# Hybrid encoder trunk on eight cores: the output weights of layer 0 are loaded during the attention, in the place of the rotary tables

## The chip, the cores and the metric

The kernel runs on the 8 cores of one Trainium2 chip. Each core computes one of the 8 batch elements on its own; no core waits for another. The metric is the device time in microseconds (us) of the slowest core. Five engines of a core run their own instruction streams and meet at semaphores: PE (TensorE, matrix products), DVE (VectorE), ACT (ScalarE), POOL (GpSimd) and SP (SyncE, which here issues DMA transfers only). DMA transfers are issued from the streams of SP and POOL and are then carried out by 16 DMA engines.

## The reference

Two layers, each with a mixer, a cross-attention into 256 memory tokens and a feed-forward block, each wrapped in two norms. The change lies at the end of the mixer of layer 0:

```python
def gdn_mla_mixer(h, cos, sin, w_in, conv_w, a_log, dt_bias, o_norm,
                  q_norm, kv_norm, w_uq, w_ukv, w_out):
    ...
    qf = (rmsnorm(c_q, q_norm) @ w_uq).reshape(b_, t_, MLA_HEADS, MLA_NOPE + MLA_ROPE)
    q_nope, q_pe = qf[..., :MLA_NOPE], qf[..., MLA_NOPE:]
    ...
    q_pe = apply_rope(q_pe, cos[:, :, None, :], sin[:, :, None, :])
    k_pe = apply_rope(k_rope, cos, sin)
    out_b = mla_attention(q_nope, q_pe, k_nope, k_pe, v_b).reshape(b_, t_, MLA_VW)
    return jnp.concatenate([out_a, out_b], axis=-1) @ w_out

def reference(...):
    ...
        x = x + rmsnorm(y, g[1])
        h = rmsnorm(x, g[2])
        x = x + rmsnorm(memory_cross_attention(h, mem_n, xa_wq[layer], xa_wkv[layer],
                                               xa_wo[layer]), g[3])
```

`w_out` of layer 0 is the 1024 x 1024 matrix `e_w_out`, f32 in HBM, kept as bf16 in SBUF under the name `e_wout` (16 KB in each of 128 partitions, 2 MB in all).

## The kernel before

The program is ten stages one after the other: front, gdn (delta rule of layer 0), mla (attention of layer 0), out0 (output product of layer 0), xa0 (cross-attention), ffn0, lru, out1, xa1, ffn1. At the end of a stage each of the five engines drains and raises the semaphore `stage_end`; at the start of the next, each waits until all five have done so (`stage_end`, `stage_begin`, L302 to L309). So a stage's work, its transfers too, starts when the slowest engine of the stage before has finished. In a few places a transfer is issued a stage ahead, if its place in SBUF is free by then. Places are given by hand in `lay_out` (L104): a `Map` has a running address `top`, tiles that live at different times are put on the same address by setting `top` back.

The mla stage. POOL first issues the loads of `wuq` and `wukv` (L1490, L1492). PE makes the rotary parts of the queries in four blocks of 512 columns; DVE multiplies them by the tables `k.cos` and `k.sin` (L1684), POOL combines the products into `o1` and `o2` (L1498, L1500). This is the last use of the two tables, and the last thing that POOL does in the stage. When the fourth block is done, SP copies `o1` and `o2` into the four `qa` tiles with eight transfers of 128 KB within SBUF (L1476), waits until all eight have landed (L1479), and then reloads `x` with four transfers of 2 MB (L1482). Meanwhile PE makes the projections (PROJ, 48 of them), and then waits for the eight transfers (`qrope_in`) before the first product of the attention, `pe_top` of unit 0. The attention itself runs for 16 units and takes its weights and keys from SBUF only.

The out0 stage. SP loads the norm's `gain` (512 KB, L385), which DVE scales (L391). POOL issues two transfers for `e_wout` (L2673), then the four weights of the next stage: `xwk`, `xwqT`, `xwv`, `xwo` (L1761, 2 MB each). PE (`pe_out`, L431) waits for `wout_in`, that is for both `e_wout` transfers, and then makes 16 tiles of 128 rows with 16 products of 128x512 each, into two pairs of PSUM banks by turns. For each tile ACT sums the squares (L404) and makes the norm's factor (L406, L409), DVE scales the tile into one of two `tmp` buffers (L418) and frees the bank pair, POOL adds it to `x` (L425). DVE's scaling also waits for the `gain`.

Where the tiles lie: `e_wout` lies at `mix`, on `c_qnT` and `c_kvnT`, followed by the two `tmp` buffers (`e_tmp`) on `ka` and `cos`. `c_qnT`, `c_kvnT` and `ka` are read in the mla stage, and during its attention `PTm` and `rec` lie on the first 10 KB from `mix`, so `e_wout` has no free place there before the attention ends.

out1, the same product for layer 1, has its weights already loaded when it starts.

Of the kernel before, what the change touches and what calls it, by code (L numbers as in the profile page):

```python
# [6 lines left out]
F32 = mybir.dt.float32  # L7
# [8 lines left out]
D = 1024  # L16
# [87 lines left out]
def lay_out(nc, plan):  # L104
    k = K()
# [8 lines left out]
    m = Map(nc)  # L114
# [14 lines left out]
    mix = m.top  # L129
    k.c_qnT = m.tile("c_qnT", (2, T), BF16)  # L130
    k.c_kvnT = m.tile("c_kvnT", (2, T), BF16)
    k.ka = m.tile("ka", (T,), BF16)
    k.cos = m.tile("cos", (T,), F32)
    k.sin = m.tile("sin", (T,), F32)
    k.rank_cols = m.tile("rank_cols", (2, 2), F32)
    core = m.top
# [74 lines left out]
    m.top = mix  # L211
    k.PTm = [m.tile("PTm", (512,), BF16) for _ in range(8)]
    k.rec = m.tile("rec", (512,), F32)
    m.top = mix
    k.e_wout = m.tile("e_wout", (8, D), BF16)
    k.e_tmp = [m.tile("tmp", (D,), F32) for _ in range(2)]

    m.top = base
    k.x_tmp = [m.tile("tmp", (D,), F32) for _ in range(2)]
# [82 lines left out]
def stage_end(k, eng, who, st):  # L302
    eng.drain().then_inc(k.S("stage_end").sem, k.S("stage_end").up(who, st))  # L303


def stage_begin(k, eng, st):
    i = STAGES.index(st)
    if i > 0:
        eng.wait_ge(k.S("stage_end").sem, 5 * i)  # L309
# [148 lines left out]
def pool_out(k, st, tmp):  # L458
    for i, t in enumerate(range(16)):
        if st == "out0" and t % 4 == 0:  # L460
            k.nc.gpsimd.wait_ge(k.S("x_in").sem, 64)
        pool_post(k, st, i, t, tmp)
# [1024 lines left out]
def pool_mla(k):  # L1487
    pool, S, d = k.nc.gpsimd, k.S, k.dram
    stage_begin(k, pool, "mla")
    pool.dma_start(out=k.wuq, in_=d["w_uq"].rearrange("(kc kp) n -> kp kc n", kp=128)).then_inc(  # L1490
        S("wu_in").sem, S("wu_in").up("uq", by=16))
    pool.dma_start(out=k.wukv, in_=d["w_ukv"].rearrange("(kc kp) n -> kp kc n", kp=128)).then_inc(  # L1492
        S("wu_in").sem, S("wu_in").up("ukv", by=16))
    q = S("pool_qrope")
    for tb in range(4):
        tbs = slice(tb * 512, (tb + 1) * 512)
        pool.wait_ge(S("dve_qrope").sem, S("dve_qrope").at(tb, 1))
        pool.tensor_tensor(out=k.o1[:, tbs], in0=k.rot[0], in1=k.rot[1], op=ALU.subtract).then_inc(q.sem, q.up(tb, 0))  # L1498
        pool.wait_ge(S("dve_qrope").sem, S("dve_qrope").at(tb, 3))
        pool.tensor_tensor(out=k.o2[:, tbs], in0=k.rot[2], in1=k.rot[3], op=ALU.add).then_inc(q.sem, q.up(tb, 1))  # L1500
    stage_end(k, pool, "pool", "mla")


# [248 lines left out]
def pool_xa_weights(k, l):  # L1752

    pool, S, d = k.nc.gpsimd, k.S, k.dram
    kv = d["xa_wkv"][l].rearrange("(kc kp) n -> kp kc n", kp=128)
    for name, t, src in (("xwk", k.xwk, kv[:, :, 0:D]),
                         ("xwqT", k.xwqT, d["xa_wqT"][l].rearrange("(c p) n -> p c n", p=128)),
                         ("xwv", k.xwv, kv[:, :, D:2 * D]),
                         ("xwo", k.xwo, d["xa_wo"][l].rearrange("(c p) n -> p c n", p=128))):
        s = S(name + "_in")  # L1760
        pool.dma_start(out=t, in_=src).then_inc(s.sem, s.up(l, by=16))  # L1761
# [904 lines left out]
def pool_mixout(k, l):  # L2666
    pool, S, d = k.nc.gpsimd, k.S, k.dram
    st = "out%d" % l
    stage_begin(k, pool, st)
    if l == 0:  # L2670
        w_o = d["e_w_out"][0].rearrange("(kc kp) n -> kp kc n", kp=128)
        for q in range(2):
            pool.dma_start(out=k.e_wout[:, 4 * q:4 * q + 4, :], in_=w_o[:, 4 * q:4 * q + 4, :]).then_inc(  # L2673
                S("wout_in").sem, S("wout_in").up(st if q else (st, 0), by=16))
    pool_xa_weights(k, l)
    pool_out(k, st, k.e_tmp if l == 0 else k.o_tmp)
    stage_end(k, pool, "pool", st)
# [75 lines left out]
def pool_program(k):  # L2753
    pool_front(k)
    pool_gdn(k)
    pool_mla(k)
    pool_mixout(k, 0)
    pool_xa(k, 0)
    pool_ffn(k, 0)
    pool_lru(k)  # L2760
    pool_mixout(k, 1)
    pool_xa(k, 1)
    pool_ffn(k, 1)
# [15 lines left out]
def build(plan):  # L2779
    nc = bass.Bass("TRN2", target_bir_lowering=False)  # L2780
    k = lay_out(nc, plan)
    pe_program(k)
    act_program(k)
    dve_program(k)
    pool_program(k)
    sp_program(k)
    return nc, k.S.counted()
# [69 lines left out]
```

## Time and profile before

| | us |
|---|---|
| median of 3 runs | 2741.34 |
| lowest of the runs | 2738.25 |
| the profiled execution, its own time | 2741.77 |
| the profiled execution, its span (core 6) | 2740.2 |
| spans of the eight cores | 2720.4 to 2740.2 |

The span runs from the first to the last instruction that the profiler recorded on the core; the execution's own time is measured around it. All rows below are of core 6 unless another is named. A timeline's row gives the start in us, the duration in us, engine, line, operation, output and inputs, and in square brackets how long the engine was idle before it and what ended that. SPq and POOLq are the instruction queues of SP and POOL; a row of a DMA under them is its issue, not the transfer. PEclk is the share of TensorE's full clock that was granted: 1.00 is 2.4 GHz, 0.50 is 1.2 GHz.

### The profile page before, as it was taken

To read this page: it belongs to the slowest core of one execution; us is meant where nothing else is said; L and a number is where in the kernel's file an instruction comes from. 1 tells how busy PE (TensorE), PEld (TensorE's weight loads), DVE (VectorE), ACT (ScalarE), POOL (GpSimd) and SP (SyncE) were. 2 spreads that over 40 slices of the span, in tenths; PEclk is the share of its full clock that TensorE was granted. 3 is DMA by queue.
4 is the path that set the end of the run, shared out by engine and by line. 5 is a ranking of instruction groups with operands and counts; after the bars stand their busy time and mean duration, and the time that the engine had idled before them with its cause. 6 is when DMAs were issued, how large, how long until landed. Compare 5 with 4: busy or idle time off the path is not lost.

```text
span 2740.1 us, 34874 instructions; the slowest of 8 cores (2720.4 to 2740.2 us)
## 1 busy us (share of the span) xinstructions
PE 2170.2 (79%) x11852; PEld 1080.9 (39%) x11852; DVE 1119.6 (41%) x1439; ACT 1101.4 (40%) x1994; POOL 724.3 (26%) x634
## 2 busy tenths in 40 slices
PE   2678466648888658899999995676486889999998
PEld 1333265533333234444444442232134444444443
DVE  4464566655444144642221212576524662222111
ACT  2443377744334344752122113575534663122111
POOL 2232245530000230430130013366550331031002
PEclk9887667778988779999999997888698999999999
DMA  9132212214000730416403402233270405522421
GB/s 196 12 35 20 42 27 37 32 26 138 1 1 1 119 81 9 74 26 116 78 1 58 76 6 35 32 53 39 43 132 30 81 1 95 94 59 57 75 41 62
DMA packets 90850, 146.86 MB, mean 54 GB/s; under 512 B 31965, under 2 KB 55517, under 8 KB 85047
## 3 DMA queue, kind: packets, MB, share of 16 engines
q0 software_dynamic: 73280, 98.59, 23.0%
q1 hardware_dynamic: 17399, 46.05, 6.3%
q8 instruction: 100, 1.64, 0.2%
q14 instruction: 71, 0.58, 0.1%
HBM read 233.71 MB, written 8.45 MB: 88 GB/s over the span
## 4 chain that ended last, share of the span: by engine, by line
PE 64%; DVE 12%; ACT 8%; issue 7%; DMA 4%; POOL 3%; POOLq 1%; DVEq 0%; SPq 0%; ACTq 0%
PE ps L293 59%; DVE xc_g L853 2%; POOL A L2362 1%; PE ps L1627 1%; PE ps L886 1%; DMA gR_x<-gates 1%; PE ps L1628 1%; ACT PT L1979 1%; DVE tops L1710 1%; DVE xc L2652 1%; DMA qkvT<-positions 1%; DVE xc L2621 1%; DMA e_wout<-e_w_out 1%; POOLq L303 1%; PE ps L2191 0%
## 5 line engine op out<-in xcount | busy, mean ns | idle before, releaser
L293 PE MATMUL ps<-hT,wgu 128*128 128x512 bf16 x2816 | 610.1, 380 | 6.2 <-ACT hT L2254 5.2
L293 PEld LDWEIGHTS ps<-hT,wgu 128*128 128x128 bf16 x2816 | 275.7, 98 | 340.0 <-issue 9.7
L425 POOL TENSOR_TENSOR x<-x,tmp 128x1024 f32<-128x1024 f32 x96 | 236.3, 2462 | 349.7 <-DVE tmp L418 349.7
L2304 DVE TENSOR_TENSOR actT<-tmp,ps 128x512 bf16<-128x512 f32 x176 | 121.1, 688 | 484.5 <-PE ps L293 479.8
L293 PE MATMUL ps<-wout,actT 128*128 128x512 bf16 x1408 | 306.8, 379 | 4.0 <-DVE actT L2304 4.0
L2271 ACT ACTIVATE tmp<-ps 128x512 f32<-128x512 f32 x176 | 105.1, 597 | 471.0 <-PE ps L293 471.0
L418 DVE SCALAR_TENSOR_TENSOR tmp<-ps,rs,gain 128x1024 f32<-128x1024 f32 x64 | 82.2, 1284 | 356.8 <-ACT rs L409 351.5
L404 ACT ACTIVATE junk<-ps 128x1024 bf16<-128x1024 f32 x64 | 65.5, 1024 | 355.7 <-PE ps L293 355.7
L293 PEld LDWEIGHTS ps<-wout,actT 128*128 128x128 bf16 x1408 | 136.9, 98 | 167.7 <-issue 5.8
L2132 POOL DMA_DIRECT2D wgu<-ffn_w_in x44 | 25.2, 574 | 510.1 <-PE ps L293 510.1
L293 PE MATMUL ps<-VW,PT 128*128 128x512 bf16 x512 | 115.6, 379 | 33.9 <-ACT PT L1979 29.9
L1668 ACT ACTIVATE PTm<-ps 128x512 bf16<-128x512 f32 (+3 forms) x160 | 84.5, 533 | 124.7 <-PE ps L293 123.9
L293 PE MATMUL ps<-M,xhT 128*128 128x512 bf16 x512 | 120.7, 391 | 11.6 <-ACT xhT L2012 11.6
L1710 DVE TENSOR_REDUCE tops<-ps 128x1 f32<-128x1024 f32 (+4 forms) x96 | 85.6, 911 | 100.1 <-PE ps L293 99.6
L853 DVE SCALAR_TENSOR_TENSOR xc_g<-ps,conv_cols,xc_g 128x1023 f32<-128x1023 f32 (+2 forms) x72 | 92.1, 1280 | 38.8 <-ACT xc_g L739 33.5
L293 PE MATMUL ps<-hT_f,wsl_g 128*128 128x512 bf16 x384 | 99.9, 422 | 2.2 <-DVE xc_g L860 2.2
L1774 POOL TENSOR_SCALAR rs<-ss 128x1 f32<-128x1 f32 x32 | 7.0, 218 | 320.9 <-ACT junk L1992 320.9
L293 PE MATMUL ps<-hT,wx 128*128 128x512 bf16 x256 | 69.2, 433 | 23.3 <-ACT hT L2569 23.3
L293 PEld LDWEIGHTS ps<-VW,PT 128*128 128x128 bf16 x512 | 47.8, 97 | 91.5 <-issue 38.5
L293 PEld LDWEIGHTS ps<-M,xhT 128*128 128x128 bf16 x512 | 50.3, 100 | 71.8 <-issue 20.2
L2097 DVE SCALAR_TENSOR_TENSOR tmp<-ps,rs,gain 128x1024 f32<-128x1024 f32 x32 | 41.1, 1284 | 89.2 <-POOL rs L1777 89.2
L2673 POOL DMA_DIRECT2D e_wout<-e_w_out x2 | 1.6, 777 | 286.3 <-SPq L303 286.3
(322 smaller groups left out, 3840.2 us busy)
## 6 DMA issues: line engine op xcount, KB each, us to landing
wgu<-ffn_w_in POOLq DMA_DIRECT2D x44, 1024.0 KB, 8.4
xs_f<-x SPq DMA_DIRECT2D x16, 512.0 KB, 11.6
gR_x<-gates SPq DMA_DIRECT2D x32, 256.0 KB, 6.7
x<-x SPq DMA_DIRECT2D x4, 2048.0 KB, 20.3
y<-x SPq DMA_DIRECT2D x16, 512.0 KB, 2.6
gain<-norm_gains SPq DMA_DIRECT2D x12, 512.0 KB, 5.9
wsl_g<-e_w_in POOLq DMA_DIRECT2D x24, 256.0 KB, 5.5
wout<-ffn_w_out POOLq DMA_DIRECT2D x2, 2816.0 KB, 30.9
```

The lines of the kernel that those rows point to most:

```text
L293: ins = pe.matmul(out, a, b, start=(i == 0), stop=(i == len(pairs) - 1))
L303: eng.drain().then_inc(k.S("stage_end").sem, k.S("stage_end").up(who, st))
L404: act.activation(out=k.junk, in_=py, func=AF.Square, accum_out=k.ss2[:, t:t + 1]).then_inc(q.sem, q.up(st, t))
L418: dve.scalar_tensor_tensor(out=tmp[i % 2], in0=py, scalar=k.rs2[:, t:t + 1], in1=k.gain, op0=ALU.mult, op1=ALU.mult).then_inc(S("dve_post" ...
L425: pool.tensor_tensor(out=k.x[:, t, :], in0=k.x[:, t, :], in1=tmp[i % 2], op=ALU.add).then_inc(S("pool_x").sem, S("pool_x").up(st, t))
L853: dve.scalar_tensor_tensor(out=xc[:, sh:], in0=X[:, 0:1024 - sh], scalar=w[:, c, 3 - sh:4 - sh], in1=xc[:, sh:], op0=ALU.mult, op1=ALU.add ...
L886: ins = pe.matmul(out[:, h, :], lhs[:, h, :], rhs[:, h, :], start=True, stop=True)
L1668: act.activation(out=k.PTm[n % 8][:, 0:w], in_=bank(k, 4 + n % 2)[:, 0:w], func=AF.Exp, scale=192.0 ** -0.5).then_inc(S("act_exp").sem, S( ...
L1710: dve.tensor_reduce(out=k.tops[:, place, j:j + 1], in_=bank(k, top_bank(u, what), 2)[:, 0:c1 - c0], axis=AX.X, op=ALU.max).then_inc(S("dve ...
L2097: dve.scalar_tensor_tensor(out=k.x_tmp[t % 2], in0=bank(k, 4 + 2 * (t % 2), 2), scalar=k.rs2[:, t:t + 1], in1=k.gain2, op0=ALU.mult, op1=A ...
L2271: act.activation(out=k.sgate[n % 2], in_=bank(k, (n % 2) * 2), func=AF.Silu).then_inc(S("ffn_silu").sem, S("ffn_silu").up(l, hf, fc, tb))
L2304: dve.tensor_tensor(out=k.actT[:, fc, tb * 512:(tb + 1) * 512], in0=k.sgate[n % 2], in1=bank(k, (n % 2) * 2 + 1), op=ALU.mult).then_inc(ac ...
```

## The change

`e_wout` moves to the address of `k.cos` and `k.sin` (8 KB each in a partition, together exactly its 16 KB). Its two transfers are issued by POOL at the end of the mla stage's program, behind the last combination of the rotary parts, instead of at the start of out0. By then POOL has waited for DVE's last product with the tables. The two `tmp` buffers of out0 move: one behind `PTm` and `rec` in the old region, one to `core`, where the attention's weights were. What is computed, and in which order each engine computes it, stays.

```diff
@@ lay_out
     k.ka = m.tile("ka", (T,), BF16)
+    cossin = (m.top + 63) // 64 * 64
     k.cos = m.tile("cos", (T,), F32)
     k.sin = m.tile("sin", (T,), F32)
@@ lay_out
     k.PTm = [m.tile("PTm", (512,), BF16) for _ in range(8)]
     k.rec = m.tile("rec", (512,), F32)
-    m.top = mix
+
+    m.top = cossin
     k.e_wout = m.tile("e_wout", (8, D), BF16)
-    k.e_tmp = [m.tile("tmp", (D,), F32) for _ in range(2)]
+    m.top = mix + 10752
+    k.e_tmp = [m.tile("tmp", (D,), F32)]
+    m.top = core
+    k.e_tmp.append(m.tile("tmp", (D,), F32))
@@ pool_mla
         pool.tensor_tensor(out=k.o2[:, tbs], in0=k.rot[2], in1=k.rot[3], op=ALU.add).then_inc(q.sem, q.up(tb, 1))
+
+    w_o = d["e_w_out"][0].rearrange("(kc kp) n -> kp kc n", kp=128)
+    for h in range(2):
+        pool.dma_start(out=k.e_wout[:, 4 * h:4 * h + 4, :], in_=w_o[:, 4 * h:4 * h + 4, :]).then_inc(
+            S("wout_in").sem, S("wout_in").up("out0" if h else ("out0", 0), by=16))
     stage_end(k, pool, "pool", "mla")
@@ pool_mixout
     stage_begin(k, pool, st)
-    if l == 0:
-        w_o = d["e_w_out"][0].rearrange("(kc kp) n -> kp kc n", kp=128)
-        for q in range(2):
-            pool.dma_start(out=k.e_wout[:, 4 * q:4 * q + 4, :], in_=w_o[:, 4 * q:4 * q + 4, :]).then_inc(
-                S("wout_in").sem, S("wout_in").up(st if q else (st, 0), by=16))
     pool_xa_weights(k, l)
```

POOL's instructions at the border of mla and out0 before (o_q is `o1`/`o2`; the wait for `stage_end` is the start of out0):

```order
L1498 TENSOR_TENSOR o_q_180<-rot_q_176,rot_q_177 128x512 [waits dve_qrope]
L1500 TENSOR_TENSOR o_q_181<-rot_q_178,rot_q_179 128x512 [waits dve_qrope]
L2673 DMA e_wout_191<-e_w_out 128x4x1024 [waits stage_end]
L2673 DMA e_wout_191<-e_w_out 128x4x1024
L1761 DMA xwk_220<-xa_wkv 128x8x1024
L1761 DMA xwqT_221<-xa_wqT 128x8x1024
```

Here the two `e_wout` transfers stand behind the wait for the end of the stage, and ahead of the weights of xa0. The same place in the changed kernel (its line numbers are 5 to 10 higher):

```order
L1503 TENSOR_TENSOR o_q_180<-rot_q_176,rot_q_177 128x512 [waits dve_qrope]
L1505 TENSOR_TENSOR o_q_181<-rot_q_178,rot_q_179 128x512 [waits dve_qrope]
L1509 DMA e_wout_191<-e_w_out 128x4x1024 x2
L1771 DMA xwk_220<-xa_wkv 128x8x1024 [waits stage_end]
L1771 DMA xwqT_221<-xa_wqT 128x8x1024
```

The two transfers now follow the last combination with no wait between, and the wait for `stage_end` sits on `xwk`. No other engine's instructions change place.

## Rows read from the trace of the kernel before

**Rows 1.** The page: span of the profiled core and of all cores.
```profile
span 2740.2 us, 34874 instructions; the slowest of 8 cores (2720.4 to 2740.2 us)
```
**Rows 2.** Chain that ended last, in order of time: start us, us, what.
```profile
914.63 17.36 DMA e_wout<-e_w_out
932.12 37.97 PE ps L293 x160
...
995.19 2.94 POOLq L303
...
1018.27 9.17 PE ps L293 x64
```
**Rows 3.** Timeline from the end of mla into out0.
```profile
912.54 0.69 DVE L1742 TENSOR_TENSOR mixT<-ps,rec 128x512 bf16<-128x512 f32 x1 [17.17 <-ACT rec L1658]
913.35 0.35 SPq L385 DMA_DIRECT2D gain<-norm_gains  x1
913.83 1.55 POOL L2673 DMA_DIRECT2D e_wout<-e_w_out  x2 [287.00 <-DVEq L303]
915.36 0.91 POOL L1761 DMA_DIRECT2D xwk<-xa_wkv  x1
...
919.32 0.69 DVE L391 TENSOR_SCALAR gain<-gain 128x1024 f32<-128x1024 f32 x1 [6.09 <-DMA gain<-norm_gains]
...
932.12 45.08 PE L293 MATMUL ps<-e_wout,mixT 128*128 128x512 bf16 x192 [21.16 <-DMA e_wout<-e_w_out]
...
940.09 1.28 DVE L418 SCALAR_TENSOR_TENSOR tmp<-ps,rs,gain 128x1024 f32<-128x1024 f32 x1 [20.08 <-ACT rs L409]
```
**Rows 4.** Windows there: us, engines' busy time, PEclk, DMA share, GB/s.
```profile
911.00:914.00 3.00, 0.00 (x0) 0.00 (x0) 0.69 (x1) 1.23 (x2) 0.17 (x1) 0.87 0.00 0
914.00:932.00 18.00, 0.00 (x0) 0.00 (x0) 0.69 (x1) 0.00 (x0) 4.90 (x6) 0.50 0.94 150
...
937.00:938.00 1.00, 1.00 (x5) 0.39 (x4) 0.00 (x0) 0.00 (x0) 0.00 (x0) 0.95 0.99 145
```
**Rows 5.** Timeline at the start of out1.
```profile
1986.36 9.75 PE L293 MATMUL ps<-hT,mT 128*128 128x512 bf16 x32 [18.87 <-SPq L303]
1986.72 0.94 POOL L1761 DMA_DIRECT2D xwk<-xa_wkv  x1 [4.20 <-SPq L303]
```
**Rows 6.** Timeline of the mla stage, from the last rotary combination to the first attention product.
```profile
625.57 1.26 POOL L1500 TENSOR_TENSOR o_q<-rot_q,rot_q 128x512 bf16<-128x512 f32 x1
...
626.91 5.02 SPq L1476 DMA_DIRECT2D qa<-o_q  x8
...
633.72 5.96 SPq L1482 DMA_DIRECT2D x<-x  x4
...
647.27 0.22 PE L293 MATMUL ps<-kn,mixT 128*128 128x128 bf16 x1 [1.16 <-DVE Vm L1688]
```
**Rows 7.** DMA issues of the run: KB each, median us from issue to landing.
```profile
xs_f<-x SPq DMA_DIRECT2D x16, 512.0 KB, 11.9
...
y<-x SPq DMA_DIRECT2D x16, 512.0 KB, 2.6
...
qa<-o_q SPq DMA_DIRECT2D x8, 128.0 KB, 2.3
...
wab<-e_w_in POOLq DMA_DIRECT2D x1, 16.0 KB, 50.0
```
**Rows 8.** Tiles e_wout (first) and gain (second): landing times.
```profile
DMA to landing us min/median/max: 11.9/14.7/17.4
DMA to landing us min/median/max: 3.6/5.2/7.8
```
**Rows 9.** DMA issues from 900 to 1000 us.
```profile
xwk<-xa_wkv POOLq DMA_DIRECT2D x1, 2048.0 KB, 30.0
```
**Rows 10.** Tile e_wout on core 2 (first) and core 5 (second): PE's wait for it.
```profile
  PE ps L293: 18.9, 1
  PE ps L293: 22.7, 1
```

## The prediction, on record before the changed kernel ran

> **What bounds the kernel now.** I read the page first for the span [rows 1], then the chain of work that ended last in order of time. Nearly all of it is PE's products; the reader is to look for the places where it leaves PE. One of the longest lies between the attention and the output product of layer 0: the chain stands on the transfer of `e_wout` for 17.36 us, and PE goes on at 932.12 [rows 2]. The timeline of that place says why [rows 3]. DVE's last instruction of mla starts at 912.54 and takes 0.69, so the stage is over at 913.23; SP is released at 913.35, POOL issues both `e_wout` transfers from 913.83, and PE's first product starts at 932.12 after 21.16 us of idleness which the landing of `e_wout` ended. No other wait of PE's stands there: its only two are the stage's end and `wout_in`.
>
> Then I asked the windows for the clock [rows 4]. In 911 to 914 the mean is 0.87, so it fell from 1.00 to 0.50 about 0.8 us before 914 (0.13 x 3 us / 0.5), near 913.2; it is 0.50 through the wait, and 0.95 in 937 to 938: it rose near 937.1, some 5 us after PE began. The first tile of out0 is made at half clock.
>
> **The change, part by part.**
>
> *The wait that goes.* Where would PE start if `e_wout` lay there? out1 is the same product with its weights already loaded: PE starts at 1986.36, POOL's first issue is recorded at 1986.72, 0.36 us later [rows 5]. Put beside POOL's release in out0 this gives 913.83 - 0.36 = 913.47. So PE's start moves by 932.12 - 913.47 = 18.65 us.
>
> *What is late next.* After PE come ACT's sum and DVE's first scaling, which began at 940.09, 7.97 us after PE [rows 3]. With the same half clock it would begin at 913.47 + 7.97 = 921.44. It also needs the `gain`, whose load SP issues as before; its scaling ended at 919.32 + 0.69 = 920.01 [rows 3]. So 1.4 us are left and the whole 18.65 stay. Two bounds hang on this. If PE started at full clock (its pause would now be some 2.5 us, and the clock fell just at 913.2), tile 0 would be ready sooner, but the gain caps what that gives at 1.4 us: upper bound 20.1. If the gain came late, that costs. Its twelve loads landed within 3.6 to 7.8 us [rows 8]; here 5.9 or so. At 7.8 it would be ready near 921.9, a loss of 0.5. The far bound is that it moves as slowly as the first half of `e_wout`, 11.9 us: scaled at about 926.0, a loss of 4.6. I take 0, since what it runs beside (a POOL load that starts half a microsecond after it) is there in both kernels.
>
> *The transfers where they are put.* POOL's last combination ends at 625.57 + 1.26 = 626.83 [rows 6]. The two issues took 1.55 us there [rows 3] and will take that here; behind them POOL has only its stage end, which nobody needs for another 285 us. That is no cost. But SP issues its eight `qa` transfers from 626.91 on, and has seen them land by 633.72 [rows 6]; PE waits for them. Its first attention product starts at 647.27, and what it waited for last was DVE's copy of V, not `qa` [rows 6]. So `qa` may come 647.27 - 633.72 = 13.5 us later at no cost. Both are now on the DMA engines at once. If they share evenly, `qa`'s 6.8 us become 13.6 and end at 640.5: free. The lower bound of the cost is 0. The upper one: all of `e_wout` goes first. From issue to its last landing took 932.0 - 913.83 = 18.2 us [rows 2, 3]; 626.83 + 18.2 + 6.8 = 651.8, which is 4.5 us after 647.27. The nearest row to choose by is an SP load among POOL loads: `xs_f` in the front stage lands in 11.9 us, `y`, of the same size with nothing beside it but its own kind, in 2.6 [rows 7]. That is 4.6 times as long. `qa`'s 2.3 us would become 10.6, and SP's issues end at 626.91 + 5.02 = 631.93; 642.5 is before 647.27. I take 0.
>
> The Trainium skill bears on this choice: "DMA: Bandwidth & Descriptors", section "Queues, rings and completion order", says that each DMA engine goes round between the queues that have work, a packet at a time. By that rule `qa` is not put behind `e_wout`, and the even share with its 640.5 is the right case; by strict order of issue the sum would be 4.5 us worse. No row of this trace has just this pair side by side.
>
> *Work behind it.* SP's reload of `x` starts when `qa` has landed, and so later, by up to 18 us. It is first read by POOL after DVE's first scaling, near 921: covered by more than 200 us. The loads of the weights of xa0 are issued 1.5 us earlier and no longer queue behind `e_wout`. `xwk` was issued at 915.36 and landed 30.0 us later, at 945.4 [rows 3, 9]; its first product starts at 1018.27 [rows 2], which moves to 999.6. It stays covered by over 50 us. So the start of xa0 and all behind it move up by what out0 moves. The moved `tmp` buffers have the same size and the same users: 0.
>
> *The sum.* 18.65 + 0 + 0. The profiled execution took 2741.77 (1.6 more than its span of 2740.2), so 2723.1. The median of the runs shown, 2741.34, is 0.4 below that execution: 2722.7. The time is that of the slowest core. On the other cores PE's wait for `e_wout` is between 18.9 and 22.7 us [rows 10], core 6 having 21.16, so each gains between 16 and 20; which core is slowest may change, and the result with it by a microsecond or two.
>
> **The rivals.**
>
> *The gain or `qa` takes over part of the wait.* For it: 1.4 us of room for the gain, 13.5 for `qa`, and new traffic beside `qa`. Against it: the shares above. With `qa` at its upper bound the sum is 2722.7 + 4.5 = 2727.2; with the gain at its bound 2727.3; with both 2731.8.
>
> *`qa` is stuck, and the kernel is slower.* In the front stage a POOL load of 16 KB (`wab`) took 50.0 us to land, behind larger ones [rows 7]. If `qa` met the same, its last transfer would land at 631.9 + 50.0 = 681.9, the attention would start 34.6 us late, and the time would be 2722.7 + 34.6 = 2757.3. It costs anything from a landing after 647.3, and makes the kernel slower from one after 665.9. Against it: `wab` stood behind loads of its own queue, while `qa` is on SP's; `xs_f` shows what another queue does to SP's loads.
>
> *Nothing is won.* The wait comes back further down, since something in xa0 or out0 ends last anyway, or PE's start hangs on something other than `e_wout`: 2741.3. Against it: PE's wait names `e_wout` on cores 2, 5 and 6 alike [rows 3, 10], `xwk` has 50 us of room, and out1 starts at once without the load.
>
> **How the numbers follow.** Forecast 0.81; the partial take-over 0.12; nothing won 0.04; slower by a stuck `qa` 0.03. The forecast's own spread: 1.4 us for a clock that stays up, 2 for the cores, and some 3 as between the lowest run shown (2738.25) and the median, together 2722.7 less 8, at the low end about 2714. The high end takes in the partial take-over with both bounds: 2732. A measurement of this kernel can tell about 2% from no change, some 55 us; a gain of 18.65 is 0.7%. So within 2% has 0.97, faster by more has 0.01, and slower by more (a `qa` still later than in the rival) 0.02.
>
> **What would show it.** Right: POOL issues `e_wout` near 627; PE's first attention product stays near 647 and is still released by DVE's copy of V; PE's first product of out0 starts about 0.2 us after the mla stage ends, at half clock for some 5 us; DVE's first scaling there waits for ACT and not for the gain; out0's length from PE's start to its end stays; xa0's first product on `xwk` still waits for ACT. Wrong: the first attention product waits for `qa`; DVE's scaling is released by the gain; PE in out0 waits for anything but the stage's end; the products of the attention take longer, which no term above allows for.

## The result, and the profile after

The changed kernel takes 2721.1 us (median of 5 runs) against 2744.8 for the kernel before beside it: a ratio of 0.9915, 95% interval 0.9899 to 0.9932, which is 18.7 to 27.7 us less. Two more measurements of the same kernel gave 0.9929 (0.9917 to 0.9942) and 0.9928 (0.9909 to 0.9947), some 19.5 us. Two of the five runs of each kernel were slow as a whole (2785.95 and 2975.57 us after, 2962.75 and 2972.59 before), and the ratio leaves them out; the others have means of 2718.6 and 2741.5. The forecast was 2722.7, a gain of 18.65.

The rows of after that answer to those of before. The page, the span of the slowest core (now core 2) and of all [rows 1]:

```profile
span 2719.8 us, 34688 instructions; the slowest of 8 cores (2699.1 to 2719.8 us)
```

The timeline of core 2 from the end of mla into out0 [rows 3] (start, duration, engine, line, operation; in brackets the idle time before it and its releaser; line numbers are up to 10 higher than before):

```profile
908.61 0.69 DVE L1752 TENSOR_TENSOR mixT<-ps,rec 128x512 bf16<-128x512 f32 x1 [16.37 <-ACT rec L1668]
909.42 0.35 SPq L390 DMA_DIRECT2D gain<-norm_gains  x1
909.60 7.07 PE L298 MATMUL ps<-e_wout,mixT 128*128 128x512 bf16 x31 [2.56 <-DVEq L308]
...
913.31 1.02 ACT L409 ACTIVATE junk<-ps 128x1024 bf16<-128x1024 f32 x1 [4.80 <-PE ps L298]
...
914.81 0.20 ACT L414 ACTIVATE rs<-rs 128x1 f32<-128x1 f32 x1
916.68 0.69 DVE L396 TENSOR_SCALAR gain<-gain 128x1024 f32<-128x1024 f32 x1 [7.39 <-DMA gain<-norm_gains]
...
917.56 2.48 DVE L423 SCALAR_TENSOR_TENSOR tmp<-ps,rs,gain 128x1024 f32<-128x1024 f32 x2 [0.18 <-DVE gain L396]
...
918.99 16.35 PE L298 MATMUL ps<-e_wout,mixT 128*128 128x512 bf16 x72 [2.33 <-DVE tmp L423]
```

PE's wait for `e_wout` is gone: it begins 0.30 us after DVE's last instruction of mla, idle for 2.56 us in place of 21.16, and DVE's stage end released it. A new wait stands in its place on this core. ACT had the norm's factor ready at 914.81 + 0.20 = 915.01; DVE scaled at 917.56, because the `gain` landed only at 916.68 less a little. PE then stood still for 2.33 us. The windows show why the factor was so early [rows 4] (us, the engines' busy times, PEclk, DMA share, GB/s):

```profile
908.00:909.00 1.00, 0.00 (x0) 0.00 (x0) 0.39 (x1) 0.50 (x1) 0.00 (x0) 1.00 0.00 0
909.00:910.00 1.00, 0.40 (x2) 0.22 (x3) 0.30 (x1) 0.00 (x0) 0.11 (x1) 1.00 0.00 0
910.00:914.00 4.00, 3.95 (x19) 1.85 (x19) 0.00 (x0) 0.69 (x1) 3.41 (x4) 1.00 0.49 90
```

The clock stays at 1.00 through the pause and after it. That is so on some cores and not on others: the products of out0 by tile `e_wout`, first on core 0, then on core 2 (min/median/max ns), and the windows of core 0:

```profile
L298 PE MATMUL ps<-e_wout,mixT x256: 376/379/634, 908.6 to 967.0; 128*128 128x512 bf16 x128
L298 PE MATMUL ps<-e_wout,mixT x251: 376/379/379, 909.6 to 968.8; 128*128 128x512 bf16 x126
```
```profile
909.00:910.00 1.00, 1.00 (x4) 0.34 (x3) 0.00 (x0) 0.00 (x0) 1.00 (x2) 0.64 0.00 0
910.00:911.00 1.00, 1.00 (x4) 0.43 (x3) 0.00 (x0) 0.00 (x0) 1.00 (x2) 0.50 0.00 0
...
912.00:913.00 1.00, 1.00 (x4) 0.40 (x3) 0.00 (x0) 0.00 (x0) 0.39 (x1) 0.65 0.55 205
```

PE's first product on core 0 starts at 908.6. The granted clock there falls to 0.50 (1.2 GHz) near 909.3 and is back at 1.00 near 912.7: the products of 634 ns lie in that stretch. Core 1 is alike. On cores 5 and 7 the clock fell 0.3 us before PE's start and was back 3.1 us after it; on cores 2, 3, 4 and 6 it stayed up. Before, it was at half on every core from the wait on, until 2.6 to 5.7 us after PE's start.

The mla stage of core 2 [rows 6], and its DMA issues from 595 to 700 us (KB each, median us to landing) [rows 7]:

```profile
622.75 1.55 POOL L1509 DMA_DIRECT2D e_wout<-e_w_out  x2
622.88 5.14 SPq L1481 DMA_DIRECT2D qa<-o_q  x8
...
637.44 7.64 SPq L1487 DMA_DIRECT2D x<-x  x4
...
642.86 0.22 PE L298 MATMUL ps<-kn,mixT 128*128 128x128 bf16 x1 [1.16 <-DVE Vm L1698]
```
```profile
x<-x SPq DMA_DIRECT2D x4, 2048.0 KB, 20.8
e_wout<-e_w_out POOLq DMA_DIRECT2D x2, 1024.0 KB, 17.2
qa<-o_q SPq DMA_DIRECT2D x8, 128.0 KB, 9.2
```

A `qa` transfer now takes 9.2 us in place of 2.3, and all eight have landed 14.6 us after SP's first issue in place of 6.8. The first attention product is still released by DVE's copy of V, with the same 1.16 us of idleness: 5.4 us of the room are left, on the other cores 3.7 to 7.7.

To see where the time went on all cores, and not on the slowest alone, this table gives for each profiled run the means over the eight cores, worked out from their timelines. "PE" is from the end of mla (DVE's last normalisation) to PE's first product of out0; "out0" from the end of mla to SP's `memt` load, which opens xa0; "to the end" from the end of mla to the end of the span; "qa" the time from SP's first `qa` issue to its first `x` load, least and most of the cores. Ratios are to the kernel before, with their intervals.

| run | ratio | PE | out0 | to the end | qa |
|---|---|---|---|---|---|
| before | | 18.2 | 83.7 | 1825.4 | 6.7 to 6.8 |
| after | 0.9915 (0.9899, 0.9932) | 0.3 | 65.3 | 1807.5 | 12.7 to 15.5 |
| x1, after again | 0.9929 (0.9917, 0.9942) | 0.3 | 65.2 | 1808.6 | 12.2 to 15.7 |
| x2, behind qa | 0.9930 (0.9917, 0.9942) | 0.3 | 65.2 | 1807.3 | 6.7 to 6.9 |
| x3, gain early | 0.9931 (0.9918, 0.9943) | 0.3 | 64.5 | 1807.6 | 12.3 to 15.4 |
| x4, more beside qa | 0.9922 (0.9909, 0.9934) | 0.3 | 65.3 | 1807.6 | 12.8 to 14.0 |
| x5, places only | 0.9995 (0.9985, 1.0006) | 17.9 | 83.6 | 1825.0 | 6.7 to 6.8 |
| x6, half | 0.9978 (0.9968, 0.9989) | 12.6 | 78.2 | 1820.8 | 12.1 to 13.9 |
| x7, late | 0.9936 (0.9923, 0.9948) | 0.4 | 65.3 | 1807.5 | 6.7 to 6.8 |
| x8, gain and mem early | 0.9911 (0.9897, 0.9924) | 0.3 | | 1801.4 | 12.6 to 14.1 |
| x9, after again | 0.9928 (0.9909, 0.9947) | 0.3 | 65.0 | 1808.8 | 12.5 to 15.9 |
| x10, x8 again | 0.9905 (0.9891, 0.9919) | 0.3 | | 1800.8 | 12.7 to 15.2 |

out0 lost 18.4 us, 17.9 of them in PE's start. What follows it did not change. (x8 and x10 load `memt` at the start of out0, which leaves their "out0" empty.)

### The profile page after: what moved, and what is told of

It is laid out like the page before. It is cut to its first block, busy times and chain, and to the rows that moved or that the text cites. A ratio compares the mean times of both kernels' runs of the same rounds, so it can differ in the third digit from the quotient of the medians.

```text
span 2719.8 us, 34688 instructions; the slowest of 8 cores (2699.1 to 2719.8 us)
## 1 busy us (share of the span) xinstructions
PE 2152.8 (79%) x11666; PEld 1080.0 (40%) x11852; DVE 1119.4 (41%) x1439; ACT 1101.2 (40%) x1994; POOL 723.7 (27%) x634
## 4 chain that ended last, share of the span: by engine, by line
PE 64%; DVE 12%; ACT 8%; issue 8%; POOL 3%; DMA 3%; POOLq 1%; DVEq 0%; SPq 0%; ACTq 0%
PE ps L298 59%; DVE xc_g L858 2%; POOL A L2372 1%; PE ps L1638 1%; ACT PT L1989 1%; PE ps L1637 1%; PE ps L891 1%; DVE tops L1720 1%; DVE xc L2662 1%; DMA gR_x<-gates 1%; DVE xc L2631 1%; DMA qkvT<-positions 1%; POOLq L308 1%; ACT Pb_y L1180 1%; ACT Qb_y L1189 1%
## 5 line engine op out<-in xcount | busy, mean ns | idle before, releaser
L409 ACT ACTIVATE junk<-ps 128x1024 bf16<-128x1024 f32 x64 | 65.5, 1023 | 337.0 <-PE ps L298 337.0
L298 PE MATMUL ps<-M,xhT 128*128 128x512 bf16 x494 | 117.1, 391 | 12.5 <-ACT xhT L2022 11.6
## 6 DMA issues: line engine op xcount, KB each, us to landing
x<-x SPq DMA_DIRECT2D x4, 2048.0 KB, 20.8
```

Source lines behind the costliest of these rows:

```text
L298: ins = pe.matmul(out, a, b, start=(i == 0), stop=(i == len(pairs) - 1))
L409: act.activation(out=k.junk, in_=py, func=AF.Square, accum_out=k.ss2[:, t:t + 1]).then_inc(q.sem, q.up(st, t))
```

## The experiments

**x1: the changed kernel again.**

> The changed kernel once more. Theory: the change takes 18 to 20 us out of the stretch from SP's gain load to SP's memt load (83.6 us on the mean of the cores before, 65.2 after) and nothing anywhere else; what the first measurement showed beyond that (some 4 us) is the scatter of the front and gdn stages between executions. Then the ratio lies between 0.990 and 0.995, the stretch is again 64 to 66 us on every core, and the start of mla (587 to 600 us before, 583 to 595 after) lies anywhere in that band. Rival (the change also shortens the stages ahead of it, by its new places): the start of mla is again below 596 on every core and its mean again 2 us below the 592.9 of before.

Ratio 0.9929; out0 65.2 us on the mean (64.6 to 65.3). The start of mla, taken as SP's first mask load, lay between 585.7 and 593.4, its mean 589.5; before it was 585.9 to 599.1 with 591.6 (not the 592.9 that the expectation has). So the early start came again, as the rival had it, and the profiles alone don't settle it: the two kernels without the early load have means of 591.6 (before) and 593.0 (x5, with the new places), the ten profiles with it 587.7 to 592.2. The spans of the cores in all the executions that the ratios go by do. Their mean is 17.9 us below that of the kernel before in x1 and 17.1 in x9 (standard errors 0.7 and 1.2), and 0.6 (1.0) in x5. PE's start alone accounts for 17.9, so next to nothing is left for the stages ahead, and I take the early start as scatter. In x4 it is 19.9 (0.7), which stays unexplained.

**x2: the loads behind qa.**

> POOL waits until the eight qa transfers have landed, and only then issues the two loads. Theory (the DMA engines share themselves out between qa and e_wout, and the 13 us of room hide it): qa's eight transfers again land within 6.7 us instead of 13 to 15, the first attention product comes as long after SP's first qa issue as with the change (18.5 to 20.5 us), and the time is that of the changed kernel within 2 us. Rival (the loads beside qa cost time at the start of the attention, or make POOL's stage end or the projections late): the kernel is faster than the changed one by 3 us or more.

```diff
+    pool.wait_ge(S("qrope_in").sem, S("qrope_in").at(3, 1))
     w_o = d["e_w_out"][0].rearrange("(kc kp) n -> kp kc n", kp=128)
```

The DMA issues of its slowest core from 600 to 700 us:

```profile
x<-x SPq DMA_DIRECT2D x4, 2048.0 KB, 30.6
e_wout<-e_w_out POOLq DMA_DIRECT2D x2, 1024.0 KB, 26.3
qa<-o_q SPq DMA_DIRECT2D x8, 128.0 KB, 2.3
```

`qa` is back at 2.3 us and lands within 6.9; the first attention product comes 18.7 to 20.5 us after SP's first issue, as with the change (18.7 to 20.4). Ratio 0.9930. So the loads beside `qa` cost nothing that the time shows, and nothing at the start of the attention. Now `e_wout` and `x` delay each other, 26.3 and 30.6 us in place of 17.2 and 20.8, and nobody waits for them either.

**x3: the gain early.**

> SP issues out0's gain load behind the reload of x in mla instead of at the start of out0. Theory (the gain is now what ends last ahead of DVE's first scaling, but only on cores whose clock stays up): DVE scales the gain right at the start of out0; on cores with full clock the first scaling of a tile comes about 2 us sooner (5.5 us after PE's start instead of 8.0), on cores at half clock nothing changes (8.0); the stretch from the end of mla to SP's memt load is 0 to 2.5 us shorter and the time 0 to 2.5 us less than the changed kernel's. Rival (the gain's load beside xwk decides on every core): all cores gain 2 us or more.

```diff
             S("x_in").sem, S("x_in").up(q, by=16))
+    sp_gain(k, "out0", d["norm_gains"][0, 1, :])
     stage_end(k, sp, "sp", "mla")
@@ sp_mixout
-    if l == 0:
-        sp_gain(k, "out0", k.dram["norm_gains"][0, 1, :])
```

The timeline of its core 6, where the clock stayed up:

```profile
902.68 0.69 DVE L1753 TENSOR_TENSOR mixT<-ps,rec 128x512 bf16<-128x512 f32 x1 [16.38 <-ACT rec L1669]
...
903.65 0.69 DVE L396 TENSOR_SCALAR gain<-gain 128x1024 f32<-128x1024 f32 x1 [0.28 <-SPq L308]
903.67 7.55 PE L298 MATMUL ps<-e_wout,mixT 128*128 128x512 bf16 x33 [2.56 <-SPq L308]
...
909.20 1.28 DVE L423 SCALAR_TENSOR_TENSOR tmp<-ps,rs,gain 128x1024 f32<-128x1024 f32 x1 [4.86 <-ACT rs L414]
```

DVE scales the gain as the stage opens, and its first tile waits for ACT, 5.53 us after PE's start. The four cores with full clock all have 5.5, and out0 of 63.8; the four with a stretch at half clock 6.9 to 7.0, not the 8.0 of the expectation, and 65.2 to 65.3. So in the run after the gain had cost up to 2.4 us on cores with full clock (core 2: 7.96 from PE's start) and nothing on the others. The ratio, 0.9931, doesn't show it: 0.8 us on the mean of the cores is below what it resolves.

**x4: more traffic beside qa.**

> POOL issues three of the four loads of x (6 MB) right behind e_wout, so that qa meets four times the traffic in POOL's queue, and for longer; SP loads the first quarter behind qa as before. Theory (the DMA engines go round between SP's queue and POOL's, so qa gets its share whatever stands behind e_wout): qa's last landing is again 13 to 16 us after its first issue and the attention starts on time; the time is the changed kernel's within 2 us. Rival (a transfer waits for all that was issued before it): e_wout's 18 us and most of x's transfers, which took 27 us for four quarters, go first; qa lands 35 us or more after its first issue, the attention starts 15 us late or more, and the kernel is that much slower than the changed one.

The cut leaves out the waits that follow from it: those for `x_in` count one quarter, and POOL also waits for the three on `x_in2`.

```diff
-    for q in range(4):
+    for q in range(1):
         sp.dma_start(out=k.x[:, q * 4:(q + 1) * 4, :], ...)
@@ pool_mla, behind e_wout
+    for q in range(1, 4):
+        pool.dma_start(out=k.x[:, q * 4:(q + 1) * 4, :], in_=xv[:, q * 4:(q + 1) * 4, :]).then_inc(
+            S("x_in2").sem, S("x_in2").up(q, by=16))
```

DMA issues of its slowest core, core 1, from 600 to 700 us, and SP's timeline there:

```profile
x<-x POOLq DMA_DIRECT2D x3, 2048.0 KB, 35.4
...
e_wout<-e_w_out POOLq DMA_DIRECT2D x2, 1024.0 KB, 16.0
...
x<-x SPq DMA_DIRECT2D x1, 2048.0 KB, 18.1
...
qa<-o_q SPq DMA_DIRECT2D x8, 128.0 KB, 8.4
```
```profile
620.08 5.17 SPq L1482 DMA_DIRECT2D qa<-o_q  x8
633.80 0.40 SPq L1488 DMA_DIRECT2D x<-x  x1
```

With 8 MB of writes in POOL's queue in place of 2, `qa` takes as long as with the change: 8.4 us each, 13.7 in all, 12.8 to 14.0 on all cores. What is queued behind `e_wout` makes no difference to it. Nor does `qa` wait for all that was issued before it: it has landed by 633.8 here, and the second `e_wout` load lands at 640.1. The rival would have had 35 us and a late attention; it falls.

**x5: the places only.**

> e_wout and the two tmp buffers lie at their new places, but the two loads are issued at the start of out0, as before. Theory (only the moment of the load matters): PE starts out0 16 to 20 us after the end of mla as before, the stretch from the end of mla to SP's memt load is 82 to 86 us, and the time is that of the kernel before within 3 us (ratio 0.999 to 1.001). [...]

Against the changed kernel:

```diff
@@ pool_mla
-    w_o = d["e_w_out"][0].rearrange("(kc kp) n -> kp kc n", kp=128)
-    for h in range(2):
-        pool.dma_start(out=k.e_wout[:, 4 * h:4 * h + 4, :], ...)
@@ pool_mixout
+    if l == 0:
+        w_o = d["e_w_out"][0].rearrange("(kc kp) n -> kp kc n", kp=128)
+        for q in range(2):
+            pool.dma_start(out=k.e_wout[:, 4 * q:4 * q + 4, :], ...)
```

PE's first product of out0 on its slowest core:

```profile
935.04 10.14 PE L298 MATMUL ps<-e_wout,mixT 128*128 128x512 bf16 x39 [21.84 <-DMA e_wout<-e_w_out]
```

The wait is back in full, and the ratio is 0.9995 (0.9985 to 1.0006). From PE's start to xa0 it takes 83.65 - 17.89 = 65.8 us, before 83.72 - 18.17 = 65.5; had the places themselves helped, that stretch would be shorter. The new places are worth nothing by themselves that this can tell.

**x6: half of it.**

> One of the two 1 MB loads is issued in mla, the other at the start of out0. Theory (PE waits for a transfer whose length goes by its bytes and a fixed part): the half that is left lands 10 to 12 us after its issue, as the first half did before; PE starts out0 10.5 to 13 us after the end of mla, and the kernel keeps about 6 to 8 us of the 18.5. Rival (PE's wait is bound by something that the size doesn't change, as the issue and the way to HBM): PE starts 16 us or more after the end of mla, and nearly nothing is kept.

```diff
@@ pool_mla
-    for h in range(2):
-        pool.dma_start(out=k.e_wout[:, 4 * h:4 * h + 4, :], ...)
+    pool.dma_start(out=k.e_wout[:, 0:4, :], in_=w_o[:, 0:4, :]).then_inc(...)
@@ pool_mixout
+    if l == 0:
+        pool.dma_start(out=k.e_wout[:, 4:8, :], in_=w_o[:, 4:8, :]).then_inc(...)
```

POOL's issue and PE's start on its slowest core, core 4:

```profile
911.82 0.74 POOL L2681 DMA_DIRECT2D e_wout<-e_w_out  x1 [286.63 <-DVEq L308]
...
924.92 7.39 PE L298 MATMUL ps<-e_wout,mixT 128*128 128x512 bf16 x25 [15.96 <-DMA e_wout<-e_w_out]
```

Here the half that is left keeps PE waiting to 13.1 us after its issue. Over the cores PE starts 11.1 to 14.3 us after the end of mla, mean 12.6; expected were 10.5 to 13, and four cores lie above that. Half of the bytes take away 18.2 - 12.6 = 5.6 us, less than a third of the wait: a bit less than the 6 to 8 expected, and far from the rival's nothing. The ratio, 0.9978, is 3.0 to 8.8 us.

**x7: late.**

> POOL issues the two loads only when unit 14 of the 16 of the attention is done, some 17 us before the end of mla, and so far behind qa and x. Theory (all that matters is that the loads have landed when mla ends; alone they take 15.7 to 18.9 us): PE starts out0 0.3 to 3 us after the end of mla, and the time is the changed kernel's plus 0 to 3 us; the attention's last unit is not slower for the traffic. Rival (the loads disturb the engines that work from SBUF): mla's length from SP's mask load to its end, 311 to 316 us, grows by more than 2 us on the mean of the cores.

```diff
+    pool.wait_ge(S("dve_oT").sem, S("dve_oT").at(14))
     w_o = d["e_w_out"][0].rearrange("(kc kp) n -> kp kc n", kp=128)
```

Its core 0, where the loads came latest: timeline, and landing times of tile `e_wout`.

```profile
907.65 0.69 DVE L1753 TENSOR_TENSOR mixT<-ps,rec 128x512 bf16<-128x512 f32 x1 [17.11 <-ACT rec L1669]
908.94 0.35 SPq L390 DMA_DIRECT2D gain<-norm_gains  x1
909.12 6.11 PE L298 MATMUL ps<-e_wout,mixT 128*128 128x512 bf16 x14 [3.04 <-POOLq L308]
```
```profile
DMA to landing us min/median/max: 10.6/13.7/16.8
```

Loads that are issued some 17 us ahead are in time on seven cores, where PE starts after 0.3 us. On core 0 the second load lands 0.3 us after the end of mla, and PE starts after 0.8. mla takes 312.6 us on the mean, 313.6 with the change, 312.8 before: the traffic in the last unit costs the engines nothing that shows. The ratio is 0.9936.

**x8 and x10: the gain and the memory early.**

> On top of the gain's early load, SP loads memt and gmem of layer 0 at the start of out0 rather than at the start of xa0 (the first tmp buffer moves on by 1536 bytes to make room). Theory (xa0's start waits for memt, 5.0 to 8.6 us from SP's issue to ACT's first use, and the chain through ACT behind it moves up as it stands): ACT begins on memt within 0.5 us of the start of xa0, its copies for the first product come 13.0 us behind that as before, so the kernel is 4.5 to 8 us faster than the changed one with the gain's early load: ratio to the kernel before 0.990 to 0.9915. Rival (ACT's sums over x or the weights of xa0 then end last, or the two loads beside xwk slow it): less than 2 us is won.

```diff
-    m.top = mix + 10752
+    m.top = mix + 12288
     k.e_tmp = [m.tile("tmp", (D,), F32)]
@@ sp_mla
+    sp_gain(k, "out0", d["norm_gains"][0, 1, :])
@@ sp_mixout
     stage_begin(k, k.nc.sync, st)
     if l == 0:
-        sp_gain(k, "out0", k.dram["norm_gains"][0, 1, :])
+        sp_mem(k, 0)
@@ sp_xa (sp_mem: the loads of memt and gmem, as they stood here)
+    if l:
+        sp_mem(k, l)
```

x8 gave 0.9911, and 1801.4 us to the end where x3 has 1807.6. Its interval still met that of the changed kernel, so both ran once more on one chip, as x9 and x10:

> The changed kernel a third time, on the chip on which the next kernel runs. Theory (18.5 us out of out0, scatter of the stages ahead of it on top): ratio to the kernel before 0.992 to 0.994, and on the mean of the cores 1807 to 1809 us from the end of mla to the end of the span.

> The kernel of x8 once more (gain, memt and gmem of layer 0 loaded early), beside the changed kernel. Theory: the memory's load leaves the chain of xa0's start, so that the mean of the cores from the end of mla to the end of the span is again 5 to 7 us below the changed kernel's on the same chip, and its time 5 to 7 us lower, up to the scatter of some 3 us of the stages ahead. Rival (what x8 showed was scatter of later stages): that stretch is within 2 us of the changed kernel's.

The start of xa0 in x9 (slowest core, core 4), by the timelines of SP and ACT, then in x10 (core 0):

```profile
975.57 0.37 SPq L1807 DMA_DIRECT2D memt<-mem  x1
...
982.94 1.06 ACT L1958 ACTIVATE junk<-memt 128x1024 bf16<-128x1024 f32 x1 [11.79 <-DMA memt<-mem]
...
995.89 1.91 ACT L1968 COPY tmp<-ps 128x1024 bf16<-128x1024 bf16 x2
```
```profile
975.30 0.34 SPq L390 DMA_DIRECT2D gain<-norm_gains  x1
...
975.43 1.06 ACT L1965 ACTIVATE junk<-memt 128x1024 bf16<-128x1024 f32 x1 [4.55 <-POOLq L308]
...
988.38 1.90 ACT L1975 COPY tmp<-ps 128x1024 bf16<-128x1024 bf16 x2
```

ACT's first use of `memt` came 7.37 us after SP's load in x9 and comes at once in x10; its copies follow 12.95 us later in both. So the chain moves up as it stands. To the end it takes 1800.8 us in x10 and 1808.8 in x9: 8.0 less on the mean of the cores, more than the 5 to 7 expected; x10 has the gain early too. Between x8 and x3, which differ by the memory (and the place of one `tmp` buffer), it is 6.1. The ratio is 0.9905 (0.9891 to 0.9919). The intervals of the two kernels still touch, but x9 and x10 ran on the same chip, and there the mean span of the cores over all the executions that the ratios go by is 8.7 us less (standard error 1.6). So traces and spans show that it beats the changed kernel, and both and the times that it beats the kernel before.

## Why the prediction was right

**The wait that goes.** 18.65 was forecast for core 6 by putting out1's start in its place. PE starts 0.3 us after the end of mla on every core; before it was 16.6 to 20.4, mean 18.2. That is 17.9 on the mean, and 18.9 - 0.3 = 18.6 on core 6. x5, which gives the wait back, gives the time back. This one term is the change. (The prediction reads the chain as nearly all PE's products; the page puts 64% of it on PE. The place that it picked, and its price, don't rest on that.)

**What is late next.** The forecast had tile 0 at half clock for some 5 us, DVE's first scaling 7.97 us after PE, and 1.4 us of room for the gain. The path was right for half of the cores only, and the stretch too long there: on cores 0, 1, 5 and 7 the scaling did wait for ACT, but the clock was back 3.1 to 4.1 us after PE's start, and the scaling came 7.0 to 7.2 us after it. On the others the clock stayed up; ACT was ready sooner and on cores 2, 4 and 6 DVE's scaling was released by the gain. The text had counted that as a sign that it was wrong. It had also bounded it, in that the gain caps what a full clock brings: not sooner than 920.01 - 913.23 = 6.8 us after the end of mla. That cap was taken from core 6's gain and does not hold: on core 3 the gain was early, ACT released the scaling, and it came 5.8 us after. Core 2, at full clock and held by the gain, has by chance the same 7.96 us from PE to DVE's scaling as core 6 had before at half clock. x3 parts the two: 5.5 us at full clock without the gain's wait, 7.0 with the stretch at half. On the mean these errors nearly cancel: from PE's start to xa0 it takes 65.0 us, before 65.5.

**qa.** That it costs nothing was right, and so was the total: an even share would stretch 6.8 us to 13.6; measured were 12.7 to 15.5. From `xs_f` a single transfer was put at 10.6 us; the slowest core has 9.2. But the total is not made up as the forecast had it. The two queues on core 2 (q0 is POOL's, q1 SP's: packets, MB, share of the 16 engines' time), first from 627 to 631 us, then from 631 to 636:

```profile
q0 software_dynamic: 263, 0.54, 87.5%
q1 hardware_dynamic: 80, 0.25, 17.0%
```
```profile
q0 software_dynamic: 295, 0.57, 60.3%
q1 hardware_dynamic: 289, 0.79, 49.5%
```

No packet of `qa` moved in the 4.3 us after its first issue (before, the first moved after 1.2 us); in the next 4 us POOL's queue had most of the time; then the two shared it about evenly until `qa` had nearly landed. On all cores of this run the second `qa` transfer landed 3.1 to 3.8 us behind the first, and most of the later ones some 0.9 us apart; alone it is 0.6 from each to the next. So that the even share over the whole time gives the right total is partly luck, and why SP's queue got so little at first is open. The rule of the Trainium skill that the prediction weighed ("DMA: Bandwidth & Descriptors", "Queues, rings and completion order"), that each DMA engine goes round between the queues with work, agrees with the last 5 us here (60.3 and 49.5%) and does not by itself explain the 4 before (87.5 and 17.0%). That `qa` is not put behind all of `e_wout` is shown: on core 2 it had landed at 637.4 and the second `e_wout` load at 644.3, and x4's longer queue changes nothing. The rival of a stuck `qa` falls with it. The room was 13.5 us on core 6 (11.8 to 13.7 on the cores) and 6 to 9 of it are used, so x2, which frees them, wins nothing.

**The work behind.** xa0 and all after it moved up as it stood: "to the end" less "out0" is 1825.4 - 83.7 = 1741.7 before and 1807.5 - 65.3 = 1742.2 after. xa0's first product on `xwk` still waits for ACT on every core.

**The size.** The first measurement, 23 us, is some 4 more than the term; the later ones, 19.4 and 19.7, are not. That the median of 2721.1 lies within 1.6 us of the forecast is partly luck too: the mean in the ratio, 2718.6, is 4.1 below it. In the profiled executions the slowest core left gdn at 599.1 before (core 6) and 593.3 after (core 2), 5.8 us earlier, while the mean of the cores differs by 2.0. As the time is that of the slowest core, this scatter goes into it. The forecast had allowed 2 us for the cores.

**Left open.** Whether the clock holds over the 2.6 us pause was not steered by any run; it fell differently on the same core from run to run. Over the nine profiles with both loads ahead of out0 it held on 23 of 72 cores; the four of eight in the run after are more than usual.

## What to carry to other kernels

A weight load at the head of a stage, with nothing else for PE to do, cost its whole flight here, 18 us, and moving it into a stage that hardly uses the DMA engines was worth just that, as some place was free by then: ask which tile has died. Before the move, look for the small transfers that it will run beside, and compare their stretched time (here twice) with the time to their first use. Look also at when the stage's end is needed: POOL's waited for its loads here (below). After the move, the next load at the head of the stage is the one to move: the gain gave up to 2.4 us on the cores that it held, `memt` 6 to 8.

## What the runs showed of the hardware

In the run after, PE's pause of 2.56 us at the end of the attention left the granted clock at 1.00 (2.4 GHz) on cores 2, 3, 4 and 6. On cores 5 and 7 it fell to 0.50 at 0.3 us before the pause ended, on 0 and 1 only 0.7 us after. The stretch at half clock in the first tile costs 7.0 - 5.5 = 1.5 us (x3).

POOL's drain, the end of its stage, lasted here until the loads that POOL had issued just before had landed; SP's did not. The drains at the end of mla (ns; start in us): POOL's on core 6 before, then POOL's and SP's on core 2 after:

```profile
L303 POOLq DRAIN  x1: 1557/1557/1557, 625.5 to 625.5; - x1
```
```profile
L308 POOLq DRAIN  x1: 22188/22188/22188, 622.4 to 622.4; - x1
L308 SPq DRAIN  x1: 124/124/124, 645.1 to 645.1; - x1
```

POOL's ends at 644.5, 0.2 us after the second `e_wout` load has landed (644.3). SP's ends at 645.2, and its loads of `x` land at 667.5. In the ten profiles with a load ahead of it, on all eight cores, POOL's drain ended 0.16 to 0.33 us after the last landing, whether that came early or late: it lasted 12.5 to 14.5 us with half of the bytes (x6), 17.9 to 22.2 after, 30.4 to 33.0 with the loads slowed by `x` (x2) and 41.4 to 43.0 with 6 MB more (x4). Without a load there it took 1.6 (before, x5). In the change this costs nothing, as mla ends some 265 us later. In x7 on core 0 it did: the second load, issued at 891.9, landed 16.8 us later at 908.7, and SP went on at 908.94, 0.60 us after DVE's end in place of 0.12.

Half of the bytes saved less than a third of the wait: 2 MB kept PE from its start for 18.2 us, the 1 MB that was left for 12.6.
